# Two products for the softmax logits, and another order of the splits on VectorE and ScalarE

### What does this kernel compute?

```python
proj = jnp.einsum('bsd,de->bse', h, w_in)
q, k, v, f_logit = jnp.split(proj, [D_MODEL, 2 * D_MODEL, 3 * D_MODEL], axis=-1)
q = heads(q) * (FOX_HEAD_DIM ** -0.5)
k = heads(k)
v = heads(v)
log_f = jax.nn.log_sigmoid(f_logit + b_f)
c = jnp.cumsum(log_f, axis=1).transpose(0, 2, 1)
...
    logits = jnp.einsum('bhqd,bhkd->bhqk', qb, k)
    logits = logits + cb[:, :, :, None] - c[:, :, None, :]
    logits = jnp.where(q_pos[:, None] >= key_pos[None, :], logits, -jnp.inf)
    p = jax.nn.softmax(logits, axis=-1)
    return jnp.einsum('bhqk,bhkd->bhqd', p, v)
```

### What does the change do?

A head's key tile now holds the high part in its own 64 rows and the low part in the other 64; the query tile q_twice holds the high part of the queries in both halves. One product over 128 rows then gives high by high and high by low, and a second one of q_lo (with zero rows) and the key tile gives low by high: two products of a block where there were three. The keys are split for each head by itself. On ScalarE a pair's queries take four writes instead of two, and its keys two instead of one; on VectorE the keys' low part takes two instead of one. On VectorE the division (fox_divided) now comes right behind the low part of the probabilities, and the result's rows and the splits stand behind it, by heads over blocks 2 to 5; ScalarE's writes of queries and keys go by heads too. Fewer tiles are zeroed at the start.

```diff
     here[0] = phase_at
     a_hi = place("a_hi", KT * T, f32r, [KT, T])
     a_lo = place("a_lo", KT * T, f32r, [KT, T])
-    q_hi, q_lo, k_hi, k_lo = [[place(f"{n}{b}", T, f32r) for b in range(2)] for n in ("q_hi", "q_lo", "k_hi", "k_lo")]
-    q_hi, q_lo = [[(t[b], qz[2 * j + b]) for b in range(2)] for j, t in enumerate((q_hi, q_lo))]
+    q_twice = [[place(f"q_twice{b}{a}", T, f32r) for a in range(2)] for b in range(2)]
+    k_both, q_lo = [[(place(f"{n}{b}", T, f32r), qz[2 * j + b]) for b in range(2)] for j, n in enumerate(("k_both", "q_lo"))]
     fv = place("fv", T)
     va_both = place("va_both", 8 * P, f32r, [2, NT, P])
     low_rows, weighed = place("low_rows", T), place("weighed", T)
...
     v_pl = Steps(ctx, nc, "fox_prob_low", units("pl"))
     v_va = Steps(ctx, nc, "fox_value_low", ["vl0", "vl1"])
     v_proj = Steps(ctx, nc, "fox_proj_scaled", ["qs", "ks", "vs"])
-    v_qlow = Steps(ctx, nc, "fox_proj_low", ["ql", "kl"])
+    v_qlow = Steps(ctx, nc, "fox_proj_low", ["ql", "kl0", "kl"])
     v_fox = Steps(ctx, nc, "fox_result_low", ["s0", "s1", "lo"])
     a_e = Steps(ctx, nc, "fox_exp", units("e"))
     a_ph = Steps(ctx, nc, "fox_prob_high", units("ph"))
     a_va = Steps(ctx, nc, "fox_value_high", ["vh0", "vh1"])
-    a_proj = Steps(ctx, nc, "fox_proj_high", ["q", "k", "v"])
+    a_proj = Steps(ctx, nc, "fox_proj_high", ["q", "k0", "k", "v"])
     a_fox = Steps(ctx, nc, "fox_result_high", ["x0", "x1", "hi"])
...
             a, r = divmod(n, NT)
             qs, ks = slice(r * P, (r + 1) * P), slice(0, (r + 1) * P)
-            qh, ql, kh, kl = [t[i % 2] for t in (q_hi, q_lo, k_hi, k_lo)]
             if i == 0 and n == 0:
                 pe.wait_ge(v_fg.sem, v_fg.at("zero_qz"))
             if n == 0:
+                pe.wait_ge(v_qlow.sem, v_qlow.at("kl0", i))
+            elif n == NT:
                 pe.wait_ge(v_qlow.sem, v_qlow.at("kl", i))
             if n >= 2 or i:
                 pe.wait_ge(v_s.sem, v_s.at(f"s{(n - 2) % U}", i if n >= 2 else i - 1))
-            for j, (l_, r_) in enumerate(tri(qh[a][:, qs], ql[a][:, qs], kh[:, ks], kl[:, ks])):
-                nc.tensor.matmul(ps[4 + n % 2][:, ks], l_, r_, start=(j == 0), stop=False)
+            for j, q in enumerate((q_twice, q_lo)):
+                nc.tensor.matmul(ps[4 + n % 2][:, ks], q[i % 2][a][:, qs], k_both[i % 2][a][:, ks], start=(j == 0), stop=False)
             p_L.did(nc.tensor.matmul(ps[4 + n % 2][:, qs], ident_b[:], late_b[:], start=False, stop=True), f"L{n}")
...
         norm_act(act, norms[2], gains(0, 0), None)
-        def fox_round(i, what):
+        def fox_round(i, what, heads=range(2)):
             j = "qkv".index(what)
             act.wait_ge(v_proj.sem, v_proj.at(what + "s", i))
...
             elif i >= 2:
                 act.wait_ge(p_L.sem, p_L.at(f"L{U - 1}", i - 2))
             if what == "q":
-                for a in range(2):
+                for a in heads:
                     rows = slice(a * FOX_D, (a + 1) * FOX_D)
-                    ins = A(q_hi[i % 2][a][rows, :], ps[0][rows, :], ACT.Identity, scale=-float(FOX_D) ** -0.5)
+                    for o in range(2):
+                        ins = A(q_twice[i % 2][a][o * FOX_D:(o + 1) * FOX_D, :], ps[0][rows, :], ACT.Identity,
+                                scale=-float(FOX_D) ** -0.5)
+            elif what == "k":
+                for a in heads:
+                    rows = slice(a * FOX_D, (a + 1) * FOX_D)
+                    ins = A(k_both[i % 2][a][rows, :], ps[1][rows, :], ACT.Identity)
+                    if a == 0:
+                        a_proj.did(ins, "k0")
             else:
-                ins = A({"k": k_hi[i % 2], "v": fv}[what][:], ps[j][:], ACT.Identity)
-            a_proj.did(ins, what)
+                ins = A(fv[:], ps[2][:], ACT.Identity)
+            if 1 in heads:
+                a_proj.did(ins, what)
         def fox_cbc(i):
...
         fox_round(0, "v")
         fox_expo(0, 0)
         fox_expo(0, 1)
-        fox_round(1, "q")
+        fox_round(1, "q", range(1))
         act.wait_ge(rows_out, 48)
         for i in range(PAIRS):
             if i + 1 < PAIRS:
...
                         cols = slice(a * FOX_D, (a + 1) * FOX_D)
                         a_va.did(A(va_both[:, a, :, cols], ps[3][:].rearrange("p (s c) -> p s c", c=P)[:, :, cols],
                                    ACT.Identity), f"vh{a}")
-                if i + 1 < PAIRS and n in (2, 5):
-                    fox_round(i + 1, "k" if n == 2 else "v")
+                if i + 1 < PAIRS and n in (2, 3):
+                    fox_round(i + 1, "k", range(n - 2, n - 1))
+                if i + 1 < PAIRS and n == 5:
+                    fox_round(i + 1, "v")
                 if i + 2 < PAIRS and n == U - 1:
-                    fox_round(i + 2, "q")
+                    fox_round(i + 2, "q", range(1))
+                if i + 1 < PAIRS and n == 0:
+                    fox_round(i + 1, "q", range(1, 2))
         fox_low_rows(PAIRS - 1, 1)
         fox_result(PAIRS - 1)
         out_act(act, outs[2], C_FOXOUT, (KT,), (0, 1, 2, 4, 5), lambda n: C_FOXOUT + max(n + 1, 2))
...
             return V.memset(t[(1 - a) * FOX_D:(2 - a) * FOX_D, :].bitcast(f32), 0.0)
-        for t in (q_hi[0], q_lo[0], q_hi[1], q_lo[1]):
-            zeros(t[0], 0)
-        v_fg.did(zeros(q_lo[1][1], 1), "zero_q")
+        zeros(q_lo[0][0], 0)
+        v_fg.did(zeros(q_lo[1][0], 0), "zero_q")
         def fox_scale(i, j):
...
         dve.wait_ge(norms[2].a2.sem, norms[2].a2.at("rstd"))
         dve.wait_ge(gemm_done, C_GATE2 + 1)
         v_fg.did(V.tensor_tensor(ps[3][R, :], ps[3][R, :], rms[R, :], ALU.mult), "zs")
-        def fox_low(i, what):
-
-            dve.wait_ge(a_proj.sem, a_proj.at(what[0], i))
-            if what == "ql":
-                for a in range(2):
-                    rows = slice(a * FOX_D, (a + 1) * FOX_D)
+        def fox_low(i, what, *heads):
+
+            for a in heads:
+                rows, other = [slice(o * FOX_D, (o + 1) * FOX_D) for o in (a, 1 - a)]
+                if what == "ql":
+                    dve.wait_ge(a_proj.sem, a_proj.at("q", i))
                     ins = V.scalar_tensor_tensor(q_lo[i % 2][a][rows, :], ps[0][rows, :], -float(FOX_D) ** -0.5,
-                                                 q_hi[i % 2][a][rows, :].bitcast(f32), ALU.mult, ALU.subtract)
-                v_qlow.did(ins, "ql")
-            else:
-                v_qlow.did(V.tensor_tensor(k_lo[i % 2][:], ps[1][:], k_hi[i % 2][:].bitcast(f32), ALU.subtract), "kl")
+                                                 q_twice[i % 2][a][rows, :].bitcast(f32), ALU.mult, ALU.subtract)
+                else:
+                    dve.wait_ge(a_proj.sem, a_proj.at("k" if a else "k0", i))
+                    ins = V.tensor_tensor(k_both[i % 2][a][other, :], ps[1][rows, :], k_both[i % 2][a][rows, :].bitcast(f32),
+                                          ALU.subtract)
+                    if a == 0:
+                        v_qlow.did(ins, "kl0")
+            if 1 in heads:
+                v_qlow.did(ins, what)
         fox_scale(0, 0)
         fox_scale(0, 1)
-        fox_low(0, "ql")
+        fox_low(0, "ql", 0, 1)
         dve.wait_ge(a_fg.sem, a_fg.at("abs"))
         v_fg.did(V.tensor_scalar(fz[R, :], ps[3][R, :], prm[R, COL["fox_b"]:COL["fox_b"] + 1], 0.0, ALU.add, ALU.min), "z0")
         dve.wait_ge(a_fg.sem, a_fg.at("ln"))
...
         v_fg.did(V.tensor_tensor(ps[3][R, :], fz[R, :], fl[R, :], ALU.subtract), "lf")
         dve.wait_ge(v_fg.sem, v_fg.at("lf"))
         v_fg.did(V.tensor_tensor_scan(fc[R, :], one_row[R, :], ps[3][R, :], 0.0, ALU.mult, ALU.add), "c")
-        fox_low(0, "kl")
-        zeros(q_hi[0][1], 1)
+        fox_low(0, "kl", 0, 1)
+        zeros(q_lo[1][1], 1)
         v_fg.did(zeros(q_lo[0][1], 1), "zero_qz")
         fox_scale(0, 2)
-        zeros(q_hi[1][1], 1)
         def fox_negated(i, n):
...
                 ahead = (i, n + 2) if n + 2 < U else (i + 1, n + 2 - U)
                 if ahead[0] < PAIRS:
                     fox_negated(*ahead)
+                fox_prob_low(i, n)
+                if ahead[0] < PAIRS:
+                    fox_divided(*ahead)
                 if i and n == 0:
                     fox_add_rows(i - 1, 1)
-                fox_prob_low(i, n)
-                if i and n == 0:
                     fox_rest(i - 1)
                 if n == NT + 2:
                     fox_add_rows(i, 0)
-                if i + 1 < PAIRS and n in (1, 3):
-                    fox_low(i + 1, "ql" if n == 1 else "kl")
-                if ahead[0] < PAIRS:
-                    fox_divided(*ahead)
+                if i + 1 < PAIRS and n in (2, 3):
+                    fox_low(i + 1, "ql", n - 2)
+                if i + 1 < PAIRS and n in (4, 5):
+                    fox_low(i + 1, "kl", n - 4)
                 if n == 1:
                     dve.wait_ge(a_va.sem, a_va.at("vh1", i))
```

### What did one profiled run look like?

One profiled execution on the slowest core, in us unless ns is written; L12 is line 12 of the kernel. 1 busy time (PEld: TensorE's weight loads), 2 busy tenths in 40 slices (PEclk: granted clock), 3 DMA queues, 4 the chain that ended last, 5 costly groups with the idle time before them and its releaser, 6 DMA issues.

```text
span 2231.9 us, 26833 instructions
## 1 busy us (share of the span) xinstructions
PE 2179.8 (98%) x9588; PEld 1707.0 (76%) x9588; DVE 1116.3 (50%) x1982; ACT 664.0 (30%) x1142; POOL 1497.8 (67%) x741
## 2 busy tenths in 40 slices
PE   7999999999999999999999999999999999999997
PEld 3877777868888887788867888886787777888885
DVE  6889984984333104777643222105877835222102
ACT  3413335122222103444442111104555534111100
POOL 5868675757777887645379777886333258777785
PEclk9999999999999999999999999999999999999999
DMA  6323223633323332222123333332222122333332
GB/s 248 101 84 95 78 83 122 250 128 103 94 91 92 99 104 85 86 76 76 48 95 95 94 94 94 99 103 81 65 67 67 58 69 82 94 94 94 94 104 85
DMA packets 56371, 215.98 MB, mean 97 GB/s; under 512 B 6216, under 2 KB 6216, under 8 KB 53088
## 3 DMA queue, kind: packets, MB, share of 16 engines
q1 hardware_dynamic: 52992, 206.96, 28.8%
q10 hardware_dynamic: 3296, 7.91, 1.0%
HBM read 212.70 MB, written 2.15 MB: 96 GB/s over the span
## 4 chain that ended last, share of the span: by engine, by line
PE 76%; DVE 11%; POOL 5%; issue 3%; ACT 2%; DMA 2%; SPq 0%; DVEq 0%; POOLq 0%; ACTq 0%
PE ps L370 60%; DVE y L2035 5%; PE ps L602 2%; POOL w_lo L979 2%; POOL w_hi L973 2%; DMA raw<-in_wstream 2%; PE ps L407 2%; PE ps L1283 1%; PE ps L393 1%; PE ps L1191 1%; PE ps L394 1%; PE ps L397 1%; DVE qk L2046 1%; PE ps L1314 1%; PE ps L1420 1%
## 5 line engine op out<-in xcount | busy, mean ns | idle before, releaser
L979 POOL TENSOR_TENSOR w_lo<-raw,w_hi 128x1024 fp32r<-128x1024 f32 x335 | 815.5, 2434 | 200.3 <-ACT w_hi L1878 176.4
L973 POOL TENSOR_TENSOR w_hi<-raw,ones 128x1024 fp32r<-128x1024 f32 x304 | 580.7, 1910 | 402.9 <-DMA raw<-in_wstream 402.4
L370 PE MATMUL ps<-u_hi,w_hi 128*128 128x512 f32 x1760 | 715.8, 407 | 6.1 <-DVE qk L2046 2.4
L370 PE MATMUL ps<-u_lo,w_hi 128*128 128x512 f32 x1760 | 695.5, 395 | 0.0
L370 PE MATMUL ps<-u_hi,w_lo 128*128 128x512 f32 x1760 | 695.1, 395 | 0.0
L370 PEld LDWEIGHTS ps<-u_hi,w_hi 128*128 128x128 f32 x1760 | 331.4, 188 | 85.9 <-issue 6.2
L370 PEld LDWEIGHTS ps<-u_hi,w_lo 128*128 128x128 f32 x1760 | 330.2, 188 | 80.5
L370 PEld LDWEIGHTS ps<-u_lo,w_hi 128*128 128x128 f32 x1760 | 331.0, 188 | 75.7 <-issue 3.6
L370 PE MATMUL ps<-f_hi,w_hi 128*128 128x512 f32 x528 | 208.6, 395 | 0.0
L370 PE MATMUL ps<-f_lo,w_hi 128*128 128x512 f32 x528 | 208.6, 395 | 0.0
L370 PE MATMUL ps<-f_hi,w_lo 128*128 128x512 f32 x528 | 208.5, 395 | 0.0
(11 more groups left out here) (366 smaller groups left out, 2905.5 us busy)
## 6 DMA issues: line engine op xcount, KB each, us to landing
raw<-in_wstream SPq DMA_DIRECT2D x342, 512.0 KB, 3.6
ada_buf<-in_ada SPq DMA_DIRECT2D x16, 1024.0 KB, 6.1
ada_start<-in_ada SPq DMA_DIRECT2D x8, 1024.0 KB, 16.8
cbc<-decay_rows ACTq DMA_DIRECT2D x7, 512.0 KB, 3.7
x<-in_xT SPq DMA_DIRECT2D x1, 2048.0 KB, 8.2
bc<-gate_rows ACTq DMA_DIRECT2D x4, 512.0 KB, 5.3
out_T<-x ACTq DMA_DIRECT2D x8, 256.0 KB, 2.2
prm<-in_params SPq DMA_DIRECT2D x1, 357.5 KB, 3.0
```

The lines of the kernel that those rows point to most:

```text
L370: last = nc.tensor.matmul(out, a, b, start=(start and k == 0 and i == 0), stop=(stop and k == nk - 1 and i == 2))
L973: g.tensor_tensor(w_hi[slot][:], raw[slot][:], ones[:, 0:1].to_broadcast([P, D]), ALU.mult).then_inc(chunk_hi, 1)
L979: g.tensor_tensor(w_lo[slot][:], raw[slot][:], w_hi[slot][:].bitcast(f32), ALU.subtract).then_inc(chunk_split, 1)
```

### How fast was the old version?

| | |
|---|---|
| time, median of three | 2236.34 us (2234.01 to 2236.71) |
| the profiled execution | 2233.94 us, span 2231.9 us |
| busy share of the span | PE 98%, POOL 67%, DVE 50%, ACT 30% |
| TensorE's waits from 870 to 1125 us, with the attention in it | 2.6 us once, product of the output projection for GpSimd's low part of a weight; 1.2 us once, projection for the low part of the queries (L2276) |
| one pair in the middle of the attention | 26.64 us from one block's N (981.37 us) to the same block's of the next pair (1008.01 us) |

### What happened to the run time?

The kernel needs nearly the same time, 0.27% more.

The changed kernel took 2241.0 us (median; 2238.57 to 2244.65) against 2235.53 us of the kernel before, measured beside it: a ratio of 1.0027, interval 1.002 to 1.0033. It is slower by 5.5 us, not faster by 6.

A forecast was written before the change was run, and what follows sets the result against it. The prediction took TensorE to bound the attention: -10.3 us of products, +3.2 of new waits and +1.2 at the start sum to about -6 us. It forecast 2230.2 us, range 2226 to 2235.5, with a chance of 0.65 for faster.

The forecast's parts named there:

- TensorE bounds the attention, so a product taken out is worth its place: 10.3 us: Attention's eight pairs: one product less in each of eight blocks saves 1.29 us of a 26.64 us pair, 10.3 us over all.
- New waits of about 0.4 us a pair: TensorE in the pairs: new waits from the changed order, near block 3's minimum and block 5's exp, 3.2 us in all.
- VectorE and ScalarE have idle time for their additional writes; only the chain from a block's logits to its transposes has little: Per pair, VectorE pays 0.68 us more, ScalarE three writes of 0.59 us; block 5's division has 0.77 us of slack.
- 1.2 us at the start, for the two additional query writes: Start of the attention: the queries' two additional writes lie on the chain the projection already waits for, adding 1.2 us.
- The way to a slower time, 2241 us: blocks 3 and 5 and the value transposes each lose 0.65 us a pair: In the pairs: these three places lose 15.6 us in all against 10.3 saved; chance of slower 0.07.

### Why was the prediction wrong?

**The main cause.** In the changed kernel the middle of the attention is set by a closed chain of steps on VectorE and ScalarE, 27.42 us a pair (from one block's step to the same step for the next pair of heads), and TensorE is no part of it. Before, a pair took 26.64 us and TensorE ran through it without a gap. The change takes 1.29 us of products out of each pair, a time that TensorE now only waits, and makes the chain of the other two engines longer than TensorE's pair ever was. Six distances between pairs, each 0.78 us longer, are 4.7 us; the whole stage is 5.0 us longer and the kernel 5.5 us (2235.53 to 2241.0 us).

The chain can be read in the trace. Here is VectorE's timeline of the changed kernel, from block 0's low part of the probabilities in one pair to the same step in the next (a bracket is idle time and what ended it):

```profile
990.03 0.29 DVE L2344 TENSOR_TENSOR pt_lo<-ps,pt_hi 128x128 fp32r<-128x128 f32 x1 [2.31 <-ACT pt_hi L1750]
...
991.07 0.69 DVE L2355 TENSOR_TENSOR weighed<-ps,low_rows 64x512 f32<-64x512 f32 x1
992.46 0.69 DVE L2360 TENSOR_TENSOR a_lo<-weighed,a_hi 128x512 fp32r<-128x512 f32 x1 [0.70 <-ACT a_hi L1762]
...
998.25 0.68 DVE L2278 TENSOR_TENSOR ps<-ps,rms 128x512 f32<-128x512 f32 x1
...
1000.07 0.69 DVE L2344 TENSOR_TENSOR pt_lo<-ps,pt_hi 128x512 fp32r<-128x512 f32 x1 [0.75 <-ACT pt_hi L1750]
...
1001.38 0.69 DVE L2289 SCALAR_TENSOR_TENSOR qz<-ps,q_twice 64x512 fp32r<-64x512 f32 x1
1002.11 0.57 DVE L2325 CUSTOM_DVE_ANT_0 ps<-ps,cbc 128x384 f32<-128x384 f32 x1
...
1004.37 0.69 DVE L2293 TENSOR_TENSOR k_both<-ps,k_both 64x512 fp32r<-64x512 f32 x1
...
1007.59 0.69 DVE L2293 TENSOR_TENSOR qz<-ps,qz 64x512 fp32r<-64x512 f32 x1
1008.31 0.70 DVE L2278 TENSOR_TENSOR ps<-ps,rms 128x512 f32<-128x512 f32 x1
...
1011.16 0.16 DVE L2333 RECIPROCAL row_inv<-row_sum 128x1 f32<-128x1 f32 x1 [0.55 <-ACT ps L1742]
...
1013.93 0.69 DVE L2278 TENSOR_TENSOR ps<-ps,rms 128x512 f32<-128x512 f32 x1
...
1017.45 0.29 DVE L2344 TENSOR_TENSOR pt_lo<-ps,pt_hi 128x128 fp32r<-128x128 f32 x1 [2.31 <-ACT pt_hi L1750]
```

In this stretch VectorE never waits for TensorE; each bracket names ScalarE. (ScalarE waits for TensorE once in the turn, 0.58 us at 1004.06 us, and then 1.35 us for VectorE.) ScalarE's own timeline fills those gaps:

```profile
991.80 0.63 ACT L1762 ACTIVATE a_hi<-weighed 128x512 fp32r<-128x512 f32 x1 [1.81 <-DVE weighed L2355]
...
998.97 0.59 ACT L1723 ACTIVATE k_both<-ps 64x512 fp32r<-64x512 f32 x1 [1.81 <-DVE ps L2278]
999.46 0.58 ACT L1750 ACTIVATE pt_hi<-ps 128x512 fp32r<-128x512 f32 x1
...
1014.65 0.59 ACT L1718 ACTIVATE q_twice<-ps 64x512 fp32r<-64x512 f32 x1 [1.35 <-DVE ps L2278]
1015.26 0.59 ACT L1718 ACTIVATE q_twice<-ps 64x512 fp32r<-64x512 f32 x1
1015.75 0.53 ACT L1742 ACTIVATE ps<-ps,mx 128x384 f32<-128x384 f32 x1
1016.29 0.20 ACT L1742 ACTIVATION_READ_ACCUMULATOR ps<-ps,mx 128x1 f32 x1
1016.52 0.59 ACT L1758 ACTIVATE low_rows<-ps 64x512 f32<-64x512 f32 x1
1017.14 0.28 ACT L1750 ACTIVATE pt_hi<-ps 128x128 fp32r<-128x128 f32 x1
```

The last rows show one link: VectorE scales the queries (1013.93), ScalarE writes them twice, then takes block 2's exp, the low rows and block 0's high part, each directly behind the other, and only then VectorE goes on at 1017.45 us. This link is no longer than before: there, too, ScalarE made two query writes at this place, one for each head, here both for one head. ScalarE before:

```profile
1010.46 0.59 ACT L1716 ACTIVATE q_hi<-ps 64x512 fp32r<-64x512 f32 x1 [1.35 <-DVE ps L2265]
...
1011.06 0.59 ACT L1716 ACTIVATE qz<-ps 64x512 fp32r<-64x512 f32 x1
```

Where the turn grew can be read by setting VectorE's row beside that of before, from block 6's minimum (1002.11; before 998.70) to the scaling of the values (1008.31; before 1003.35) and on to that of the queries (1013.93; before 1009.74). VectorE before:

```profile
998.70 0.56 DVE L2308 CUSTOM_DVE_ANT_0 ps<-ps,cbc 128x384 f32<-128x384 f32 x1
...
1003.35 0.69 DVE L2265 TENSOR_TENSOR ps<-ps,rms 128x512 f32<-128x512 f32 x1
...
1008.01 0.43 DVE L2308 CUSTOM_DVE_ANT_0 ps<-ps,cbc 128x256 f32<-128x256 f32 x1 [1.17 <-PE ps L1285]
...
1009.74 0.69 DVE L2265 TENSOR_TENSOR ps<-ps,rms 128x512 f32<-128x512 f32 x1
```

The first stretch takes 6.20 us instead of 4.65: the two key subtractions (0.69 us each, at 1004.37 and 1007.59) stand in it, where before there was none (the one of that kernel stood earlier, at 997.51 us). The second takes 5.62 us instead of 6.39, as VectorE no longer waits for TensorE there. The rest of the turn is 15.60 us in both. No run moved the key subtractions alone. Between 1000 and 1027 us VectorE is busy for 20.1 of 27 us and ScalarE for 14.0: neither is full, and together, taking turns, they are the bound.

Runs show that this chain is the cause. With one more logit product a block taken out, TensorE's work alone made shorter, the pair stayed at 27.42 us. With three steps of ScalarE and VectorE put elsewhere, and no work taken from any engine, the pair fell to 26.33 us, though the kernel still took 2241.1 us; when the last pair was spared a wait of 2.86 us that this reorder had brought, the kernel took 2235.04 us, 6 us less than the changed one. With two products and the steps of VectorE and ScalarE in the order of before, the pair was 27.81 us and the kernel 2243.95 us; with the additional query writes and one of the two key subtractions left out of that, they fell to about 26.55 and 2235.66 us.

**The steps of the prediction.**

- *TensorE bounds the attention, so a product taken out is worth its place: 10.3 us.* The reading of before was right, the step from it was not. That TensorE had no gap showed it to be the longest, not by how much. With two products in the order of before and most of the added writes left out, a pair still took 26.5 to 26.6 us, with a wait of 0.82 us for block 5's division: 0.1 us less than TensorE's 26.64, not 1.29. One additional write of the keys (0.6 us), on the way to that division, was still in it; by an estimate from these two numbers the next limit without any added work lay 0.1 to 0.7 us behind TensorE. So even then about half of the 10.3 us or more would have been lost. The Trainium skill, in "Perfetto Trace Analysis" (Identifying the Most-Contended Engine), advises to improve first the engine with the highest occupancy, and to judge TensorE by its share of the peak rate and its weight loads rather than by its busy matmuls. In the trace before that names TensorE as well (weight loads 82% of 953 to 1060 us, VectorE 73% busy), and yet it was the wrong place to save in the changed kernel, as the unchanged 27.42 us show.
- *New waits of about 0.4 us a pair.* This is the term that was mis-sized, by five: against the same steps before, TensorE lost 1.55 us at the query projection and 0.45 us at the value transposes, 2.0 us a pair. They were sought at the divisions of blocks 3 and 5, by the slack of each one against TensorE as it stood. Such slacks were not independent here: the loop as a whole was too long, and the wait moved when one place was relieved. With the query split put earlier the wait at the projection was gone, the one at the value transposes grew to 1.5 us, and the pair was 27.36 us.
- *VectorE and ScalarE have idle time for their additional writes; only the chain from a block's logits to its transposes has little.* The chain was taken for one block's, and it runs through the whole turn. In the changed kernel nearly all of the idle time is each engine waiting for the other: from 953 to 1060 us VectorE is idle for 28.6 us and waits 25.7 of them for ScalarE, and ScalarE is idle for 50.1 us and waits 47.2 of them for VectorE.
- *1.2 us at the start, for the two additional query writes.* Right: the projection's wait there grew from 1.2 to 2.4 us, and the logits of pair 0 came 1.0 us later.
- *The way to a slower time, 2241 us: blocks 3 and 5 and the value transposes each lose 0.65 us a pair.* The time was met by luck. Of the three places only the value transposes lost (0.45 us); most was lost at the query projection (1.55 us), and blocks 3 and 5 lost nothing. Blocks 3 and 5 are waited for, 0.27 and 1.55 us a pair, when the two products run in the order of before.

The first theory of the slower time, that the query split's late place cost it and the two products would keep their gain in the old order, fell as well: that kernel took 2243.95 us. The new order alone, with three products, took 2244.35 us. What of each order's chain is to be blamed on which step was not measured one by one.

### What carries over to other kernels?

When one engine runs without a gap, look for the second bound before pricing a saving: follow the two engines beside it through one whole turn of the loop, and see whether their steps, each waiting for the other, close on themselves in nearly the same time. Work taken from the busy engine is worth at most the distance to that chain, and work added to a half-idle engine is paid where it stands in the chain (here 1.2 to 1.3 us a pair for 1.9 us of writes and a subtraction). A wait that names a step is not yet its cause; if relieving it leaves the turn as long as it was, the turn is bound elsewhere.

### What did the runs show of the hardware?

A write of 64 rows costs as much as one of 128: ScalarE's 64x512 took 593 ns and its 128x512 600 ns, VectorE's subtraction 684 ns and 681 ns. Splitting a step by heads therefore doubles its time. The Trainium skill, in "ScalarE: Activation LUTs" (Step-by-step: what each stage is for), states one element a cycle and lane, whatever the function; the trace agrees, as both writes have 512 elements a lane.

TensorE's clock after a wait differed from run to run. In the kernel before, the wait of 2.6 us for a weight ahead of the output projection was followed by six products at full speed and then by eight steps of 0.43 us instead of 0.23, and the granted clock was 0.72 from 1124 to 1130 us, the lower level (1.2 GHz) in part of it. In the changed kernel the wait of 2.4 us ahead of the first query projection was followed by full speed (granted clock 1.00, 2.4 GHz); with the two products and fewer writes in the old order, the wait at the same place, as long, was again followed by six products at full speed and eight steps of 0.42 to 0.43 us, with a granted clock of 0.79 from 893 to 899 us. What decides between the two is not shown.
